# Reordering the first weight chunks, and a long convolution in three parts of channel blocks

## The chip, the cores and the metric

The kernel runs on all 8 cores of one Trainium2 chip. Each core computes 128 of the 1024 tokens with all weights, without talking to the others. The metric is the device time of the slowest core, in microseconds (us). Before the change three runs took 282.13, 282.56 and 282.61 us (median 282.56).

## The reference

One encoder layer with three parallel branches, fp32. With u = rmsnorm(x), D = 1024 and 12 x 1024 columns of `w_in`:

```
yb = val_b * sigmoid(gate_b)                        # "glu"
yb = causal_dwconv31(yb) + conv_b_b                 # the long convolution, per channel
yb = silu(layernorm(yb));  yb = (silu(z_b) * yb) @ w_out_b
ya = (silu(z_a) * b_a * causal_dwconv3(c_a * xin_a)) @ w_out_a
yx = (silu(z_x) * softmax(q k^T / sqrt(dh)) v) @ w_out_x      # k, v = rmsnorm(mem) @ w_kv
x  = x + (sigmoid(g_a)*ya + sigmoid(g_b)*yb + sigmoid(g_x)*yx) @ w_o
out = rmsnorm(x)
```

## The kernel before

**Weights.** The weights stream through the core as 72 chunks of 1 MB, `CHUNK_ORDER`, each 128 x 2048 numbers. A chunk is named (kind, n, h). SyncE (SP) issues their loads in this order into 10 slots (`RAW_SLOTS`); the load of chunk c waits until chunk c - 10 is done on TensorE (`chunk_done`). A few other loads stand at fixed places of the queue: `mem_cols` (1 MB) behind the first 8 chunks, `mem_rows` behind the first 20.

**Two kinds of chunk.** A chunk of gate, val, c_a or x_a (a "pair": two blocks of 128 channels) is multiplied as plain fp32, straight from its slot (`whole_pair`, L1091). Every other chunk is split into a high and a low half: ScalarE (ACT) rounds it into `w_hi` (L490, `round_to`, 4 slots), VectorE (DVE) computes `w_lo = raw - w_hi` in place (L750, `split_to`), and TensorE (PE) multiplies with `w_hi` first (L1058, L1059; for k L1103, L1104) and then with `w_lo` (L1064, L1110). These are "split chunks". Chunks of k hold 48 matmuls, all other split ones but v hold 12.

**Order of work.** Each engine's program is written out by hand. `past(c, ahead)` on ACT rounds all split chunks up to c + ahead, does the convolution work that `CHUNK_STEPS` gives to chunk c, and then waits until chunk c is done on PE. On DVE it splits up to c + ahead, adds the products that are there, does its own taps, and waits likewise. What uses the chunk's sum follows.

**Long convolution.** 31 taps on 8 blocks of 128 channels. ACT multiplies 24 taps (`multiply_taps`, one 128x128 ACTIVATE for a tap of a block: tap 0 into `conv_b`, L471; others into `tap_products`, L477); DVE adds a product of four blocks at a time (`add_products`, L723), and does the other 7 taps itself, multiply and add in one (`taps`, L738, one for a tap of a block). The work goes in two halves of four blocks. A half begins when its two glu pairs are there. `tap_products` has 4 slots of four blocks, so ACT may be four taps ahead of DVE's adds (`tap_added`). All of it must be done before `ln_sum` (L921), with which the layer norm of branch B begins; the softmax of branch X stands behind that on DVE.

**Later.** Chunks 0 to 19 hold gate, val, g_a, k and z_b; 20 to 35 z_a, b_a, c_a, x_a; 36 to 47 q, v, z_x; 48 to 71 the output projections and merge gates. TensorE turns `prob` (L1251) only once the four exponentials are done.

Of the kernel before, what the change touches and what calls it, by code (L numbers as in the profile page):

```python
# [53 lines left out]
def tiles(*kinds):  # L54
# [75 lines left out]
def build(nc, x_t, x_own, mem_t, mem, weights, params, final_g, out):  # L130
# [3 lines left out]
    with ctx:  # L134
# [320 lines left out]
        def _(act):  # L455
# [3 lines left out]
            def multiply_taps(count):  # L459

                for i in range(multiplied[0], min(multiplied[0] + count, CONV_HALVES * ACT_PRODUCTS)):
                    f, (tap, b) = i // ACT_PRODUCTS, divmod(i % ACT_PRODUCTS, HALF_KB)
                    c = f * HALF_KB + b
# [4 lines left out]
                    if tap == 0 and b == 0:  # L468
                        act.wait_ge(glu_done, (f + 1) * PAIRS // CONV_HALVES)
# [915 lines left out]
```

## Time and profile before

| | |
|---|---|
| median of 3 runs | 282.56 us |
| the profiled execution: its time, and the span of its slowest core | 282.33 us, 280.6 us |
| spans of the 8 cores | 278.0 to 280.6 us |
| PE busy (share of the span) | 265.4 us (95%) |
| DVE busy | 224.6 us (80%) |
| ACT busy | 213.1 us (76%) |
| mean granted TensorE clock | 0.985 to 0.990 of full |

Times of the trace count from the span's start. A busy PE is a modelled figure (matmuls are pipelined), so the start of one group of matmuls to the start of the next is the better measure. An idle time in brackets is the engine's wait just before a row, with what released it. The execution took 1.7 us longer than its slowest core's span.

### The profile page before, as it was taken

The page shows a single profiled execution, that of the slowest core. Times are in us where ns is not written, and L with a number is a line of the kernel's source. Part 1 is how long each engine was busy: PE and PEld are TensorE (multiplying, and loading weights), DVE is VectorE, ACT ScalarE, POOL GpSimd, SP SyncE. Part 2 cuts the span into 40 slices and gives each one's busy share as a digit, 9 for nine tenths or more (in the row PEclk, how much of TensorE's full clock was granted, in tenths as well). Part 3 has the DMA queues.
Part 4 walks back from the last instruction along what each step waited for, and adds up shares of the span by engine and source line. Part 5 has one row for each costly group of instructions (what it writes and reads, how often), then busy time and mean ns, then how long its engine had stood idle before and what let it go on. Part 6 is the DMA issues. An engine that isn't in the chain of part 4 may idle for free.

```text
span 280.6 us, 4160 instructions; the slowest of 8 cores (278.0 to 280.6 us)
## 1 busy us (share of the span) xinstructions
PE 265.4 (95%) x1554; PEld 232.5 (83%) x1554; DVE 224.6 (80%) x263; ACT 213.1 (76%) x349; POOL 0.7 (0%) x6
## 2 busy tenths in 40 slices
PE   7899998985999899999999999999999999999992
PEld 7799996865999799999999888888887888888892
DVE  0632417888994999999889999888959999999973
ACT  2333548969999999799998995459899887767363
POOL 0000000000000000000000000000000000000000
PEclk9999999997999999999999999999999999999997
DMA  6999999999999999999999996446989999999001
GB/s 159 312 309 334 335 332 341 336 335 347 343 325 339 335 338 328 339 317 352 326 333 335 343 320 250 154 150 207 300 264 294 297 311 343 320 348 303 13 0 75
DMA packets 11540, 80.24 MB, mean 286 GB/s; under 512 B 1280, under 2 KB 1408, under 8 KB 2048
## 3 DMA queue, kind: packets, MB, share of 16 engines
q1 hardware_dynamic: 11520, 79.98, 86.4%
q8 instruction: 12, 0.20, 0.4%
q14 instruction: 8, 0.07, 0.1%
HBM read 79.45 MB, written 0.52 MB: 285 GB/s over the span
## 4 chain that ended last, share of the span: by engine, by line
PE 50%; ACT 19%; DMA 11%; DVE 10%; issue 5%; SPq 3%; DVEq 0%; ACTq 0%
PE main L1064 12%; DMA raw<-weights 11%; PE main L1058 11%; PE main L1059 11%; PE main L1091 10%; ACT w_hi L490 7%; ACT tap_products L477 6%; DVE w_lo L750 5%; SPq L423 2%; PE turn L1116 1%; ACT conv_b L663 1%; DVE conv_b L723 1%; PE main L1132 1%; PE main L1126 1%; PE main L1127 1%
## 5 line engine op out<-in xcount | busy, mean ns | idle before, releaser
L750 DVE TENSOR_TENSOR w_lo<-raw,w_hi 128x2048 fp32r<-128x2048 f32 x56 | 126.9, 2283 | 23.2 <-ACT w_hi L490 23.2
L490 ACT ACTIVATE w_hi<-raw 128x2048 fp32r<-128x2048 f32 x56 | 106.0, 1907 | 15.1 <-DMA raw<-weights 8.5
L477 ACT ACTIVATE tap_products<-glu,param 128x128 f32<-128x128 f32 x184 | 57.5, 389 | 4.0 <-DVE conv_b L723 4.0
L1091 PEld LDWEIGHTS main<-u,raw 128*128 128x128 f32 x448 | 56.0, 190 | 1.0
L1091 PE MATMUL main<-u,raw 128*128 128x130 f32 (+1 forms) x448 | 56.5, 284 | 0.0
L1058 PE MATMUL main<-w_hi,u_hi 128*128 128x512 f32 x128 | 52.2, 408 | 1.4 <-ACT w_hi L490 1.4
L1059 PE MATMUL main<-w_hi,u_lo 128*128 128x512 f32 x128 | 50.5, 394 | 0.0
L1064 PE MATMUL main<-w_lo,u_hi 128*128 128x512 f32 x128 | 35.6, 399 | 1.7 <-DVE w_lo L750 1.7
L723 DVE TENSOR_TENSOR conv_b<-conv_b,tap_products 128x512 f32<-128x512 f32 x46 | 31.6, 686 | 3.7 <-DVE conv_b L723 2.6
L1064 PEld LDWEIGHTS main<-w_lo,u_hi 128*128 128x128 f32 x128 | 23.6, 188 | 9.1 <-DVE w_lo L750 3.7
L1058 PEld LDWEIGHTS main<-w_hi,u_hi 128*128 128x128 f32 x128 | 24.0, 188 | 6.7 <-ACT w_hi L490 1.3
L1059 PEld LDWEIGHTS main<-w_hi,u_lo 128*128 128x128 f32 x128 | 24.1, 188 | 4.8
L1103 PE MATMUL main<-mem_hi,w_hi 128*128 128x256 f32 x64 | 16.5, 296 | 3.8 <-ACT w_hi L490 3.8
L738 DVE SCALAR_TENSOR_TENSOR conv_b<-glu,param,conv_b 128x128 f32<-128x128 f32 x56 | 16.3, 346 | 1.5
L1103 PEld LDWEIGHTS main<-mem_hi,w_hi 128*128 128x128 f32 x64 | 13.0, 203 | 4.3 <-issue 4.2
L1104 PE MATMUL main<-mem_lo,w_hi 128*128 128x256 f32 x64 | 16.3, 293 | 0.0
L1104 PEld LDWEIGHTS main<-mem_lo,w_hi 128*128 128x128 f32 x64 | 13.1, 204 | 0.1
L1058 PE MATMUL main<-w_hi,mem_hi 128*128 128x512 f32 x32 | 12.8, 401 | 0.0
L1059 PE MATMUL main<-w_hi,mem_lo 128*128 128x512 f32 x32 | 12.6, 395 | 0.0
L1091 PE MATMUL main<-xt_gained,raw 128*128 128x158 f32 x64 | 8.9, 299 | 0.3 <-DMA raw<-weights 0.3
L1091 PEld LDWEIGHTS main<-xt_gained,raw 128*128 128x128 f32 x64 | 8.6, 190 | 0.5 <-DMA raw<-weights 0.5
L1064 PE MATMUL main<-w_lo,mem_hi 128*128 128x512 f32 x32 | 8.8, 395 | 0.0
(174 smaller groups left out, 316.6 us busy)
## 6 DMA issues: line engine op xcount, KB each, us to landing
raw<-weights SPq DMA_DIRECT2D x72, 1024.0 KB, 11.6
mem_cols<-mem_t SPq DMA_DIRECT2D x1, 1024.0 KB, 30.9
mem_rows<-mem SPq DMA_DIRECT2D x1, 1024.0 KB, 27.1
x_and_gains<-x_t SPq DMA_DIRECT2D x1, 640.0 KB, 6.4
x_res<-x_own SPq DMA_DIRECT2D x1, 512.0 KB, 9.4
final_gain<-final_g SPq DMA_DIRECT2D x1, 512.0 KB, 14.4
out<-out_rows SPq DMA_DIRECT2D x2, 256.0 KB, 2.2
param<-params SPq DMA_DIRECT2D x1, 148.0 KB, 14.3
```

Source lines behind the costliest of these rows:

```text
L423: sp.dma_start(raw[:, c % RAW_SLOTS, :], weights[c]).then_inc(raw_loaded[c % RAW_SLOTS], 16)
L477: act.activation(tap_products[:, g % PRODUCT_SLOTS, b, :], window, ACT.Copy, scale=weight).then_inc(tap_multiplied, 1)
L490: act.activation(w_hi[:, m % HI_SLOTS, :], raw[:, n % RAW_SLOTS, :], ACT.Copy).then_inc(hi_done, 1)
L723: dve.tensor_tensor(conv_b[:, rows, :], conv_b[:, rows, :], tap_products[:, g % PRODUCT_SLOTS, :, :], ALU.add).then_inc(tap_added, 1)
L738: dve.scalar_tensor_tensor(out=conv_b[:, c, :], in0=glu[:, c, ACT_TAPS + tap:ACT_TAPS + tap + TOK], scalar=param[:, at:at + 1], in1=conv_b ...
L750: dve.tensor_tensor(w_lo[:, n % RAW_SLOTS, :], raw[:, n % RAW_SLOTS, :], w_hi[:, m % HI_SLOTS, :].bitcast(F32), ALU.subtract).then_inc(lo_ ...
L1058: pe.matmul(into, rows_hi[:, at, rows], hi, start=at == 0, stop=False)
L1059: pe.matmul(into, rows_lo[:, at, rows], hi, start=False, stop=False)
L1064: last = pe.matmul(into, rows_hi[:, at, rows], lo, start=False, stop=at == KB - 1)
L1091: last = pe.matmul(into[:, b, :], raw[:, c % RAW_SLOTS, cols], rows[:, at, first:WIN], start=at == 0 and b == 0, stop=at == KB - 1 and b = ...
L1103: pe.matmul(into, hi, mem_hi[:, at, :], start=at == 0 and b % 2 == 0, stop=False)
L1104: pe.matmul(into, hi, mem_lo[:, at, :], start=False, stop=False)
```

## The change

The first 20 chunks come in another order: all eight of gate and val first (chunks 0 to 7), then g_a, k and z_b in turns. In the next stage z_a and c_a swap their first places. The programs of PE, ACT and DVE follow this order. The long convolution now goes in three parts, of 2, 2 and 4 channel blocks, each begun when its glu pairs are there, the first one with the very first pair. ACT now multiplies 22 taps and DVE does 9 (176 ACTIVATEs in place of 192; 72 taps on DVE in place of 56); DVE adds products 63 times in place of 46, 42 of them over two blocks (256 columns). How much of it is done at which chunk is set anew. `tap_products` keeps its size, as 8 slots of two blocks or 4 of four. The first product of a part waits until all adds of the part before are done.

```diff
-CHUNK_ORDER = ([("gate", 0, 0), ("val", 0, 0), ("gate", 0, 1), ("val", 0, 1), ("g_a", 0, 0),
...
+CHUNK_ORDER = (in_turns("gate", "val")
+               + [("g_a", 0, 0), ("g_a", 0, 1), ("k", 0, 0), ("g_a", 1, 0), ("k", 0, 1), ("g_a", 1, 1),
...
-ACT_TAPS = 24
-CONV_HALVES = 2
...
-CONV_FROM = CHUNK_AT["val", 0, 1]
-CHUNK_STEPS = {"gate": (11, 4), "val": (11, 4), "g_a": (3, 0), "z_b": (3, 0), "k": (8, 3), "c_a": (7, 3), "x_a": (7, 3),
-               "z_a": (2, 0), "b_a": (2, 0), "q": (3, 0), "v": (4, 2)}
+ACT_TAPS = 22
+PARTS = ((0, 2), (2, 4), (4, 8))
+PRODUCT_BLOCKS = 16
+
+CONV_FROM = CHUNK_AT["val", 0, 0]
+CHUNK_STEPS = {"c_a": (5, 4), "x_a": (5, 4), "z_a": (2, 0), "b_a": (2, 0), "z_b": (2, 0), "k": (6, 3), "q": (4, 0),
+               "v": (10, 5)}
+FIRST_STEPS = {("gate", 0, 1): (10, 3), ("val", 0, 1): (10, 3), ("gate", 1, 0): (10, 4), ("val", 1, 0): (8, 4),
+               ("gate", 1, 1): (8, 4), ("val", 1, 1): (2, 0), ("g_a", 1, 0): (2, 0), ("g_a", 1, 1): (2, 0)}
...
-                        if g >= PRODUCT_SLOTS and b == 0:
-                            act.wait_ge(tap_added, g - PRODUCT_SLOTS + 1)
+                        if c == first and tap > slots:
+                            act.wait_ge(tap_added, g - slots + 1)
+                        elif c == first and part:
+                            act.wait_ge(tap_added, part * ADDS)
...
+            mem_round(range(KB // 2))
+            gate_pair(3, 0)
+            mem_round(range(KB // 2, KB))
+            past(pair_at("val", 3), 1)
+            row_past("g_a", 0, 0, 1)
...
-            whole_pair("val", 1)
-            pe.wait_ge(u_lo_done, 1)
-            part("g_a", 0, 0)
             pe.wait_ge(gate_done, 1)
             whole_pair("gate", 2)
-            part("g_a", 0, 1)
             pe.wait_ge(glu_done, 1)
             whole_pair("val", 2)
```

The rows below show an engine's program, in its order. First ACT where chunk 8 is rounded (`w_hi` that waits for `raw_loaded8`). Before:

```order
L523 ACTIVATE gate<-main 128x316 [waits glu_done,chunk_done]
L490 ACTIVATE w_hi<-raw 128x2048 [waits raw_loaded8]
L477 ACTIVATE tap_products<-glu,param 128x128 x3
L540 ACTIVATE merged<-main 128x512 [waits chunk_done]
L477 ACTIVATE tap_products<-glu,param 128x128 x3
L477 ACTIVATE tap_products<-glu,param 128x128 [waits tap_added]
L477 ACTIVATE tap_products<-glu,param 128x128 x3
L477 ACTIVATE tap_products<-glu,param 128x128 [waits tap_added]
L477 ACTIVATE tap_products<-glu,param 128x128 x3
L490 ACTIVATE w_hi<-raw 128x2048 [waits raw_loaded0,chunk_done]
```

And now:

```order
L535 ACTIVATE gate<-main 128x316 [waits glu_done,chunk_done]
L542 ACTIVATE mem_hi<-mem_cols,mem_gains 128x256 [waits mem_gains_kept,mem_cols_loaded]
L542 ACTIVATE mem_hi<-mem_cols,mem_gains 128x256 x3
L502 ACTIVATE w_hi<-raw 128x2048 [waits raw_loaded8]
L489 ACTIVATE tap_products<-glu,param 128x128 [waits tap_added]
L489 ACTIVATE tap_products<-glu,param 128x128
L502 ACTIVATE w_hi<-raw 128x2048 [waits raw_loaded9,chunk_done]
L502 ACTIVATE w_hi<-raw 128x2048 [waits raw_loaded0,chunk_done]
L502 ACTIVATE w_hi<-raw 128x2048 [waits raw_loaded1]
L552 ACTIVATE merged<-main 128x512 [waits chunk_done]
```

The four roundings of `mem_hi` now stand ahead of chunk 8's `w_hi`, and the products behind it wait for `tap_added` ahead of the next `w_hi`.

DVE at the same place, the `w_lo` of chunk 8 and what surrounds it. Before:

```order
L750 TENSOR_TENSOR w_lo<-raw,w_hi 128x2048 [waits hi_done]
L738 SCALAR_TENSOR_TENSOR conv_b<-glu,param,conv_b 128x128 [waits conv_begun,chunk_done]
L738 SCALAR_TENSOR_TENSOR conv_b<-glu,param,conv_b 128x128 [waits conv_begun] x3
L750 TENSOR_TENSOR w_lo<-raw,w_hi 128x2048 [waits hi_done,chunk_done]
L723 TENSOR_TENSOR conv_b<-conv_b,tap_products 128x512 [waits conv_taps,tap_multiplied,conv_begun]
L723 TENSOR_TENSOR conv_b<-conv_b,tap_products 128x512 [waits tap_added,conv_taps,tap_multiplied,conv_begun]
```

And now:

```order
L816 SCALAR_TENSOR_TENSOR mem_lo<-mem_cols,mem_gains,mem_hi 128x256 [waits mem_hi_done,mem_gains_kept,chunk_done]
L816 SCALAR_TENSOR_TENSOR mem_lo<-mem_cols,mem_gains,mem_hi 128x256 [waits mem_hi_done] x3
L763 TENSOR_TENSOR w_lo<-raw,w_hi 128x2048 [waits hi_done]
L736 TENSOR_TENSOR conv_b<-conv_b,tap_products 128x256 [waits tap_added,conv_taps,tap_multiplied,conv_begun] x3
L809 TENSOR_TENSOR glu<-main,gate 128x316 [waits gate_done,chunk_done]
L763 TENSOR_TENSOR w_lo<-raw,w_hi 128x2048 [waits hi_done]
```

The three adds of 256 columns, the last of the first part, stand behind this `w_lo`.

DVE at the last two chunks ahead of `ln_sum`. Before:

```order
L766 TENSOR_TENSOR q_lo<-turn,q_hi 128x512 [waits q_hi_done,chunk_done]
L750 TENSOR_TENSOR w_lo<-raw,w_hi 128x2048 [waits hi_done]
L723 TENSOR_TENSOR conv_b<-conv_b,tap_products 128x512 [waits tap_added,conv_taps,tap_multiplied,conv_begun]
L738 SCALAR_TENSOR_TENSOR conv_b<-glu,param,conv_b 128x128 [waits tap_added,conv_taps,conv_begun] x2
L766 TENSOR_TENSOR v_lo<-main,v_hi 128x2x512 [waits v_hi_done,chunk_done]
L723 TENSOR_TENSOR conv_b<-conv_b,tap_products 128x512 [waits tap_added,conv_taps,tap_multiplied,conv_begun]
L921 TENSOR_REDUCE ln_sum<-conv_b 128x128 [waits conv_taps,tap_added]
```

And now:

```order
L779 TENSOR_TENSOR q_lo<-turn,q_hi 128x512 [waits q_hi_done,chunk_done]
L763 TENSOR_TENSOR w_lo<-raw,w_hi 128x2048 [waits hi_done]
L736 TENSOR_TENSOR conv_b<-conv_b,tap_products 128x512 [waits tap_added,conv_taps,tap_multiplied,conv_begun] x2
L751 SCALAR_TENSOR_TENSOR conv_b<-glu,param,conv_b 128x128 [waits tap_added,conv_taps,conv_begun] x5
L779 TENSOR_TENSOR v_lo<-main,v_hi 128x2x512 [waits v_hi_done,chunk_done]
L736 TENSOR_TENSOR conv_b<-conv_b,tap_products 128x512 [waits tap_added,conv_taps,tap_multiplied,conv_begun] x3
L934 TENSOR_REDUCE ln_sum<-conv_b 128x128 [waits conv_taps,tap_added]
```

The last chunk has two adds in place of one and five taps in place of two, and behind `v_lo` stand three adds in place of one. At the chunk before it the taps go from two to five too.

## Rows read from the trace of the kernel before

**Rows 1.** Busy us (x instructions) in two stretches; PEclk, DMA share, GB/s

```profile
60.00:80.00 20.00, 15.99 (x103) 14.44 (x102) 18.08 (x24) 18.24 (x35) 0.00 (x0) 0.91 1.00 342
100.00:120.00 20.00, 20.00 (x137) 18.16 (x137) 18.97 (x26) 18.21 (x44) 0.00 (x0) 1.00 1.00 335
```

**Rows 2.** PE in order of time: start, us, line, tile, count [idle <- releaser]

```profile
27.84 0.50 PE L1058 MATMUL main<-w_hi,u_hi 128*128 128x512 f32 x1
30.75 4.46 PE L1091 MATMUL main<-u,raw 128*128 128x158 f32 x32
34.94 0.50 PE L1058 MATMUL main<-w_hi,u_hi 128*128 128x512 f32 x1
...
66.18 0.55 PE L1103 MATMUL main<-mem_hi,w_hi 128*128 128x256 f32 x1 [3.81 <-ACT w_hi L490]
...
81.63 0.39 PE L1058 MATMUL main<-w_hi,u_hi 128*128 128x512 f32 x1
...
84.42 0.28 PE L1103 MATMUL main<-mem_hi,w_hi 128*128 128x256 f32 x1
...
90.02 0.39 PE L1058 MATMUL main<-w_hi,u_hi 128*128 128x512 f32 x1
```

**Rows 3.** Chain that ended last, z_a's first matmul: start, us, what

```profile
99.73 0.26 PE main L1058
```

**Rows 4.** PE in two stretches of 1 us; columns as in rows 1

```profile
66.00:67.00 1.00, 0.82 (x4) 0.50 0.98 352
70.00:71.00 1.00, 1.00 (x11) 1.00 0.96 319
```

**Rows 5.** ACT in order of time, 40 to 65 us

```profile
41.44 1.91 ACT L490 ACTIVATE w_hi<-raw 128x2048 fp32r<-128x2048 f32 x1 [3.73 <-DMA raw<-weights]
...
51.41 1.70 ACT L530 ACTIVATE mem_hi<-mem_cols,mem_gains 128x256 fp32r<-128x256 f32 x4
...
61.76 0.41 ACT L477 ACTIVATE tap_products<-glu,param 128x128 f32<-128x128 f32 x1 [2.44 <-DVE conv_b L723]
```

**Rows 6.** The page's costliest groups: busy us, mean ns | idle before, releaser

```profile
L750 DVE TENSOR_TENSOR w_lo<-raw,w_hi 128x2048 fp32r<-128x2048 f32 x56 | 126.9, 2283 | 23.2 <-ACT w_hi L490 23.2
L490 ACT ACTIVATE w_hi<-raw 128x2048 fp32r<-128x2048 f32 x56 | 106.0, 1907 | 15.1 <-DMA raw<-weights 8.5
L477 ACT ACTIVATE tap_products<-glu,param 128x128 f32<-128x128 f32 x184 | 57.5, 389 | 4.0 <-DVE conv_b L723 4.0
...
L723 DVE TENSOR_TENSOR conv_b<-conv_b,tap_products 128x512 f32<-128x512 f32 x46 | 31.6, 686 | 3.7 <-DVE conv_b L723 2.6
...
L738 DVE SCALAR_TENSOR_TENSOR conv_b<-glu,param,conv_b 128x128 f32<-128x128 f32 x56 | 16.3, 346 | 1.5
```

**Rows 7.** mem_cols: its issue on the SP queue, and issue to landing

```profile
7.70 1.49 SPq L431 DMA_DIRECT2D mem_cols<-mem_t  x1
...
mem_cols<-mem_t SPq DMA_DIRECT2D x1, 1024.0 KB, 30.9
```

**Rows 8.** DVE: a dependent add of 512 columns, and a product of 260

```profile
46.54 0.69 DVE L723 TENSOR_TENSOR conv_b<-conv_b,tap_products 128x512 f32<-128x512 f32 x1 [0.20 <-DVE conv_b L723]
...
115.26 0.42 DVE L822 TENSOR_TENSOR cx<-main,c_rows 128x260 f32<-128x260 f32 x1
```

**Rows 9.** DVE around the end of the long convolution

```profile
176.55 1.23 DVE L766 TENSOR_TENSOR v_lo<-main,v_hi 128x1024 fp32r<-128x1024 f32 x1 [1.55 <-ACT v_hi L640]
...
178.41 2.00 DVE L921 TENSOR_REDUCE ln_sum<-conv_b 128x128 f32<-128x1024 f32 x1
```

**Rows 10.** ACT in order of time, 165 to 189 us

```profile
169.87 0.60 ACT L623 ACTIVATE q_hi<-turn 128x512 fp32r<-128x512 f32 x1 [1.36 <-PE main L1064]
...
175.42 1.03 ACT L640 ACTIVATE v_hi<-main 128x1024 fp32r<-128x1024 f32 x1 [1.99 <-PE main L1064]
...
188.07 0.50 ACT L645 ACTIVATE prob<-prob,stat 128x256 f32<-128x256 f32 x1
```

**Rows 11.** PE: turning prob, and its next idle time

```profile
189.47 1.03 PE L1251 MATMUL turn<-ident,prob 128*128 128x128 f32 x8
...
216.24 1.20 PE L1064 MATMUL main<-w_lo,u_hi 128*128 128x512 f32 x4 [0.31 <-DVE w_lo L750]
```

More of the change, by code:

```diff
@@ L459, in multiply_taps @@
             def multiply_taps(count):
-                for i in range(multiplied[0], min(multiplied[0] + count, CONV_HALVES * ACT_PRODUCTS)):
-                    f, (tap, b) = i // ACT_PRODUCTS, divmod(i % ACT_PRODUCTS, HALF_KB)
-                    c = f * HALF_KB + b
+                for i in range(multiplied[0], min(multiplied[0] + count, len(ACT_PRODUCTS))):
+                    part, tap, c = ACT_PRODUCTS[i]
+                    first, end = PARTS[part]
                     weight = param[:, PC_CONV_B + tap * KB + c:PC_CONV_B + tap * KB + c + 1]
@@ L467, in multiply_taps @@
                         act.wait_ge(param_loaded, 16)
-                    if tap == 0 and b == 0:
-                        act.wait_ge(glu_done, (f + 1) * PAIRS // CONV_HALVES)
+                    if tap == 0 and c == first:
+                        act.wait_ge(glu_done, end // PAIR)
                     if tap == 0:
@@ L640, in _ @@
             act.activation(v_hi[:, :, half(0)], two_banks("v", 0), ACT.Copy).then_inc(v_hi_done, 1)
[L641 removed]
+            assert multiplied[0] == len(ACT_PRODUCTS), multiplied
             row_past("v", 1, 0, 3)
@@ L709, in add_products @@
             def add_products(products):
-                while added[0] < CONV_HALVES * ADDS:
+                while added[0] < len(PARTS) * ADDS:
                     g = added[0]
-                    f, tap = g // ADDS, g % ADDS + 1
-                    if f * ACT_PRODUCTS + (tap + 1) * HALF_KB > products:
+                    part, tap = g // ADDS, g % ADDS + 1
+                    first, end = PARTS[part]
+                    if first * ACT_TAPS + (tap + 1) * (end - first) > products:
                         break
-                    rows = slice(f * HALF_KB, (f + 1) * HALF_KB)
-                    dve.wait_ge(conv_begun, (f + 1) * HALF_KB)
-                    dve.wait_ge(tap_multiplied, (g + 1) * HALF_KB)
+                    at = product_slot(part, tap)
+                    dve.wait_ge(conv_begun, end)
+                    dve.wait_ge(tap_multiplied, first * ADDS + tap * (end - first))
                     if g:
@@ L1170, in _ @@
             key_part(0, 0)
-            part("z_b", 0, 1)
+            part("g_a", 1, 0)
             key_part(0, 1)
-            pe.wait_ge(g_a_done, 2)
-            part("z_b", 1, 0)
+            part("g_a", 1, 1)
+            pe.wait_ge(g_a_done, 1)
+            part("z_b", 0, 0)
             pe.wait_ge(gate_done, PAIRS)
```

150 lines of the change are left out of this document (73 added, 77 removed).

## The prediction

> **What bounds the kernel now.** I read the windows of busy time first. From 60 to 80 us PE has work for 16.0 of 20 us while ACT and DVE are busy for over 90%; from 100 to 120 us PE is busy throughout, and the DMA engines are at 1.00 in both [rows 1]. So before 100 us PE waits for the two engines that split the weights, and after it PE sets the pace. The PE timeline puts a size on that. A split chunk of 12 matmuls takes 2.8 us from start to start (81.63 to 84.42), a pair 4.2 (30.75 to 34.94), a chunk of k 5.6 (84.42 to 90.02) [rows 2]. From 27.84 us to z_a's first matmul at 99.73 [rows 2, 3] PE does four pairs, eight short split chunks and four of k: 16.8 + 22.4 + 22.4 = 61.6 us of work in 71.9 us. 10.3 us are lost. The largest piece is the wait of 3.81 us for k's first `w_hi` [rows 2]. ACT was late there because it had waited 2.44 us for a free product slot, which DVE had not emptied [rows 5]. The clock windows show what the wait brought besides: granted 0.50 (the 1.2 GHz level of 1.2 and 2.4) in the microsecond after it, 1.00 again by 70 us [rows 4].
>
> The late end I read in the DVE and ACT timelines. DVE ends the long convolution at 178.41 us, where `ln_sum` starts [rows 9], and the softmax stands behind that in its queue. ACT's exponentials end at about 188.7 (188.07 + 0.50, and a short read of the sum), and PE starts to turn `prob` at 189.47: a cover of 0.8 us. At 216.24 PE already waits 0.31 us for `w_lo` [rows 10, 11]. A later `ln_sum` is therefore paid almost in full.
>
> **The change, the early part.** PE's work is the same, only its order differs, so what counts is how much it still loses before z_a. The last four pairs need no splitting. The last of their chunks stands ahead of `mem_cols` (1 MB, 3.1 us) in the stream, so it lands near 38.6 - 3.1 = 35.5 us at the latest [rows 7, 1], and PE wants it at 40.4. They now run from 27.84 to 27.84 + 16.8 = 44.6 us without a wait. Then comes g_a.
>
> - Its `w_hi` (chunk 8, there at 41.44 [rows 5]) stands on ACT behind both halves of `mem_hi`. `mem_cols` lands at 7.70 + 30.9 = 38.6 us [rows 7]. From there ACT does four roundings (1.6, from 1.70 for four [rows 5]), eight products (2.4 at 0.30; 57.5 / 184 is 0.31 [rows 6]), a sigmoid (0.4) and four roundings (1.6): 44.6. With 1.9 for `w_hi` [rows 6] it is 46.5. PE loses 1.9.
> - `w_lo` takes DVE 2.3 [rows 6], until 48.8; PE's eight matmuls with `w_hi` end at 46.5 + 1.9 = 48.4. 0.4 lost, and the chunk ends at 49.7.
> - ACT's next instruction is the first product of part two, which waits for all adds of part one. The last three of them stand on DVE behind that `w_lo`. A dependent add starts 0.20 us after the end of the one before; for 256 columns I take the 0.42 of a product of 260 [rows 8]: 0.62 each, 48.8 + 1.9 = 50.7. Two products (0.6) and chunk 9's `w_hi` (1.9) follow: 53.2. PE has waited since 49.7, and loses 3.5. `w_lo` comes 0.4 after the `w_hi` matmuls again.
>
> That is 6.2 us, 6.5 with 0.3 for changes between kinds of matmul (27.84 to 30.75 is 2.91, not 2.8 [rows 2]). z_a then starts at 27.84 + 61.6 + 6.5 = 95.9 in place of 99.73: **3.8 us gained**.
>
> This holds if nothing else stops PE until then. ACT has from 53 to 96 us eleven `w_hi` (21.0), 36 products (11.2) and about 5 of other work: 37 of 43 us. DVE has eleven `w_lo` (25.1), 18 adds (11.2), 12 taps (16.3 / 56 = 0.29 each [rows 6], 3.5) and two `k_lo` like the `v_lo` of 1.23 [rows 9]: 42 of 43 us. That is full, but the two start ahead: walked through chunk by chunk, each `w_lo` comes 2 us or more before its matmuls. If an add of 256 columns cost as much as one of 512 (0.69 + 0.20), 18 x 0.27 = 4.9 us more would use that margin up and PE would wait 1 to 3 us at the end of the stage. If its fixed part vanished (half of 0.89, 0.45), PE would gain nothing more but 0.5 us in the bullet above. I take 0.62, since 260 columns is nearest.
>
> The Trainium skill speaks against the narrow adds: VectorE: DVE Perf Modes, section on the TRN2 errata, says SBUF operations pay a fixed cost per instruction and advises tiles of at least 512 elements. By it 42 adds of two blocks do the work of 21 and pay that part twice. The row of 260 columns (0.42 against 0.69 for 512) agrees. By the rule alone the stage would be a loss; by the sum its cost lies under PE's work.
>
> From z_a to x_a PE was the bound. ACT has 56 products in place of 72, DVE 13 adds in place of 18 for 8 more taps, so both are lighter (5.0 us; 4.0 - 2.3 = 1.7 us), with PE as cover: **nothing**. The loads: chunk 8 lands at 41.4, and twelve chunks and `mem_rows` later, at 3.1 us per MB (335 GB/s [rows 1]), chunk 20 at 82; PE needs it at 95.9 less 4.2 for the split. From there both advance at one pace as before, so this lead of 10 us stays.
>
> **The late part.** From the last place where DVE waited for PE before q, the order shows one add and eight taps more ahead of `v_lo`: 0.6 + 2.3 = 2.9 us, against an idle time of 1.55 [rows 9]. 1.4 us late. ACT has 16 products more in the q and v chunks (4.8 us) against idle times of 1.36 and 1.99 [rows 10]: 1.45 late, beside the former and not on top of it. Behind `v_lo` stand three adds in place of one, each dependent on the last: 2 x 0.89 = 1.8. `ln_sum` starts 3.2 us later against PE, the exponentials end 3.2 later, PE waits 2.4 ahead of turning `prob`, and the other 0.8 comes at the `w_lo` waits up to 216 us, where there was no cover: **3.2 us lost**. Bounds: 0, if `v_hi` and the softmax had cover that I don't see; 4.8 + 1.8 = 6.6, if none of the added work of ACT falls in its idle time.
>
> **Sum.** 282.33 (the profiled execution's own time: span 280.6 and 1.7 around it) - 3.8 + 3.2 = 281.7. The median of the runs is 0.23 above that execution, so 281.9 against 282.56.
>
> **Rivals.**
> - *The clock falls.* PE now waits 1.9, 0.4 and 3.5 us within 10 us; 3.81 us halved the clock before [rows 4]. For it: the waits come close together. Against: none is as long. It cost, from 66.18 to 73.25, 7.07 less 5.6 = 1.5 us. 283.4. The Trainium skill (TensorE: Matmul & The Clock Gate, Part 1) says that idleness returns the array to half rate and activity releases it; which of the two these gaps count as, only the run shows.
> - *The late work is covered.* 0 of the 3.2 is paid: 278.7. For it: PE is busy throughout there. Against: the 0.31 at 216, and ACT and DVE waiting for each other all the way.
> - *Slower: the late work isn't absorbed at all.* In the q and v chunks ACT's products and DVE's adds wait for each other over four slots; if ACT enters the q chunks without time to spare, its 4.8 us stay whole, `v_hi` comes 4.8 late, and `ln_sum` 6.6: 282.56 - 3.8 + 6.6 = 285.4. It decides from 3.9 us on; against it speak the 1.36 and 1.99 us of idle time.
> - *The early gain isn't there*, since DVE, full from 53 to 96 us, holds PE up by 3 us: 284.9. Against: the margins above.
>
> **How the numbers follow.** Main case 0.52, clock 0.19, covered 0.12, slower rival 0.11, no early gain 0.06. 0.2% is 0.56 us, about what a measurement of this kernel tells from no change: 282.0 to 283.1. The main case has an error of some 1.2 us and splits 0.60 faster, 0.28 same, 0.12 slower; the clock case 0.15, 0.30, 0.55; the covered case is faster, the last two slower. That makes 0.31 + 0.03 + 0.12 = 0.46 faster, 0.15 + 0.05 = 0.20 same, and 0.34 slower. The range takes the main case's own 280.0 to 283.8 and reaches to the covered case and half way to the slow ones: 279.0 to 285.0.
>
> **What would show it.** Right: z_a's first matmul near 96 us; two waits of PE near 44.6 and 50 us, the second released by a `w_hi` that stood behind products waiting for adds; `ln_sum` starting some 3 us later after the end of chunk v (0,1); a wait of over 2 us at the turning of `prob`. Wrong: z_a above 98 (splitting holds PE up again, or the clock row reads 0.50 near 53 us); no wait at `prob`; or waits for DMA between 96 and 147 us.

## The result: slower by half a per cent

The median of the changed kernel is 284.22 us against 282.63 for the one before (six runs each, taken together); the ratio of the comparable runs is 1.0052 with an interval of 1.0027 to 1.0077. Forecast were 281.9 against 282.56, faster with a chance of 0.46. The time lies inside the range of 279.0 to 285.0, the direction was wrong. One of the six executions took 313.51 us, with one die granted 0.81 to 0.82 of the clock, and is left out of the ratio. The profiled execution took 284.42 us.

The head of the page after:

```profile
span 282.6 us, 4232 instructions; the slowest of 8 cores (279.7 to 282.6 us)
PE 266.1 (94%) x1554; PEld 232.6 (82%) x1554; DVE 229.7 (81%) x296; ACT 208.7 (74%) x333; POOL 0.7 (0%) x6
```

PE has nearly as much to do as before (266.1 and 265.4 us, modelled), so most of the 2.0 us of span are waiting. In short, the early gain came as forecast, DVE lost its lead over PE in the middle, and the late work then cost more than its own length. The PE timeline of the changed kernel, core 4, by its larger waits, the start of the stage of z_a, and the turns on which the rest of the text hangs:

```profile
46.03 0.47 PE L1071 MATMUL main<-w_hi,u_hi 128*128 128x512 f32 x1 [0.65 <-ACT w_hi L502]
...
52.38 0.50 PE L1071 MATMUL main<-w_hi,u_hi 128*128 128x512 f32 x1 [2.91 <-ACT w_hi L502]
...
95.97 0.40 PE L1071 MATMUL main<-w_hi,u_hi 128*128 128x512 f32 x1
...
143.41 0.60 PE L1129 MATMUL turn<-ident,gated_z_a 128*128 128x128 f32 x4
150.22 0.60 PE L1129 MATMUL turn<-ident,gated_z_a 128*128 128x128 f32 x4
157.75 0.66 PE L1129 MATMUL turn<-ident,q_rows 128*128 128x128 f32 x4 [0.87 <-ACT q_rows L641]
...
182.58 0.49 PE L1257 MATMUL turn<-ln_sum,ones 128*128 128x128 f32 x2 [1.31 <-DVE ln_sum L934]
190.82 1.09 PE L1264 MATMUL turn<-ident,prob 128*128 128x128 f32 x8 [2.15 <-ACT prob L657]
```

What answers to rows 2 and 3: z_a starts at 95.97 in place of 99.73, the forecast 95.9; the wait of 3.81 us for k is gone, and one of 2.91 stands at 52.38. What answers to rows 11: `prob` was turned at 189.47 without a wait, now at 190.82 after one of 2.15, and two new waits stand before it.

The early mechanism is to be read on DVE and ACT, where it happened as described: three adds, each 0.20 us after the last, stand behind `w_lo`, ACT's first two products of part two wait for them, and two `w_hi` stand behind those products.

```profile
45.92 2.29 DVE L763 TENSOR_TENSOR w_lo<-raw,w_hi 128x2048 fp32r<-128x2048 f32 x1 [0.62 <-ACT w_hi L502]
48.13 0.42 DVE L736 TENSOR_TENSOR conv_b<-conv_b,tap_products 128x256 f32<-128x256 f32 x1
48.75 0.42 DVE L736 TENSOR_TENSOR conv_b<-conv_b,tap_products 128x256 f32<-128x256 f32 x1 [0.20 <-DVE conv_b L736]
49.37 0.42 DVE L736 TENSOR_TENSOR conv_b<-conv_b,tap_products 128x256 f32<-128x256 f32 x1 [0.20 <-DVE conv_b L736]
...
49.83 0.69 ACT L489 ACTIVATE tap_products<-glu,param 128x128 f32<-128x128 f32 x2 [3.94 <-DVE conv_b L736]
50.43 3.69 ACT L502 ACTIVATE w_hi<-raw 128x2048 fp32r<-128x2048 f32 x2
```

One microsecond of PE, core 4 (columns as in rows 4), shows that TensorE was granted half the clock after the wait (1.00 again by 57 us):

```profile
54.00:55.00 1.00, 1.00 (x4) 0.50 0.88 254
```

**Two distances that locate the loss.** The same instruction is found on every core, so distances between engines say more than times from the start. The first is DVE's lead over PE near 140 us: from the RECIPROCAL of `stat` to the first turn of `gated_z_a`. The second is how far `ln_sum` starts behind the second turn of `gated_z_a`. DVE's rows after, which answer to rows 9:

```profile
140.14 0.17 DVE L822 RECIPROCAL stat<-stat 128x2 f32<-128x2 f32 x1 [1.51 <-ACT stat L621]
...
176.98 1.21 DVE L779 TENSOR_TENSOR v_lo<-main,v_hi 128x1024 fp32r<-128x1024 f32 x1
...
180.61 1.91 DVE L934 TENSOR_REDUCE ln_sum<-conv_b 128x128 f32<-128x1024 f32 x1
```

The lead is 143.41 - 140.14 = 3.27 us, and `ln_sum` stands 180.61 - 150.22 = 30.39 behind the turn. Before, the lead was 147.04 - 140.86 = 6.18, and `ln_sum` stood 178.41 - 153.85 = 24.56 behind, and both numbers are the same to 0.01 us on all eight cores:

```profile
140.86 0.17 DVE L809 RECIPROCAL stat<-stat 128x2 f32<-128x2 f32 x1 [0.87 <-PE main L1064]
...
147.04 0.60 PE L1116 MATMUL turn<-ident,gated_z_a 128*128 128x128 f32 x4
153.85 0.60 PE L1116 MATMUL turn<-ident,gated_z_a 128*128 128x128 f32 x4
```

So PE came to the turn 3.63 us earlier, DVE only 0.72, and `ln_sum` was 2.20 later: of PE's gain 5.8 us were asked back where 3.2 had been reckoned. Both distances on the cores of the changed kernel, with ACT's waits for loads from 96 to 150 us. The second column counts the waits that the profile ascribes to a load. The third adds those for chunks 26 and 36, which it ascribes to "issue" or to PE, though each ended within 0.1 us of its chunk's landing.

| core after | waits named as loads | with chunks 26 and 36 | lead of DVE | `ln_sum` behind the turn | late waits of PE |
|---|---|---|---|---|---|
| 2 | 1.9 | 2.9 | 5.99 | 27.68 | 2.15 |
| 1 | 2.7 | 3.8 | 5.85 | 27.82 | 2.16 |
| 6 | 3.6 | 7.3 | 5.38 | 28.29 | 2.51 |
| 5 | 4.2 | 8.1 | 5.20 | 28.47 | 2.67 |
| 7 | 4.9 | 7.9 | 4.99 | 28.67 | 2.86 |
| 3 | 5.6 | 9.2 | 4.18 | 29.50 | 3.45 |
| 4 | 5.0 | 10.2 | 3.27 | 30.39 | 4.33 |
| 0 | 5.5 | 10.3 | 3.31 | 30.36 | 4.30 |

On every core `ln_sum` stands 33.67 us less the lead behind the turn, to 0.01 us, since DVE takes the same time from the RECIPROCAL to `ln_sum` on all of them. With the whole lead of before, 6.18, that leaves 27.49. The change thus has two late prices: 27.49 - 24.56 = 2.93 us everywhere, and 0.2 to 2.9 more where ACT waited for loads. What core 4 waits for, from 96 to 150 us (in total, times, longest); the second and third row are the waits for chunks 36 and 26:

```profile
ACT w_hi L502 <- DMA raw<-weights: 5.0, 4, 2.1
ACT w_hi L502 <- PE main L1104: 2.8, 1, 2.8
ACT w_hi L502 <- issue: 2.5, 1, 2.5
```

Before, no core but one waited for a load in that stretch, and that one for 0.75 us.

Theory at this point: the late amounts cost the 2.93, lost lead the rest, and the early order still has one avoidable wait that halves the clock. Rivals: rounding so far ahead is the fault (ACT could round less far ahead), or the amounts as such are harmless.

### The profile page after: what moved, and what is told of

It is laid out like the page before. It is cut to its first block, busy times and chain, and to the rows that moved or that the text cites. A ratio compares the mean times of both kernels' runs of the same rounds, so it can differ in the third digit from the quotient of the medians.

```text
span 282.6 us, 4232 instructions; the slowest of 8 cores (279.7 to 282.6 us)
## 1 busy us (share of the span) xinstructions
PE 266.1 (94%) x1554; PEld 232.6 (82%) x1554; DVE 229.7 (81%) x296; ACT 208.7 (74%) x333; POOL 0.7 (0%) x6
## 4 chain that ended last, share of the span: by engine, by line
PE 61%; DVE 16%; ACT 10%; issue 7%; DMA 3%; DVEq 0%; SPq 0%; ACTq 0%
PE main L1104 17%; PE main L1077 12%; PE main L1071 11%; PE main L1072 11%; DVE w_lo L763 8%; DMA raw<-weights 3%; ACT w_hi L502 3%; DVE conv_b L736 3%; PE main L1117 3%; PE main L1123 3%; PE main L1116 3%; ACT tap_products L489 2%; ACT mem_hi L542 1%; DVE conv_b L751 1%; ACT conv_b L675 1%
## 5 line engine op out<-in xcount | busy, mean ns | idle before, releaser
L489 ACT ACTIVATE tap_products<-glu,param 128x128 f32<-128x128 f32 x168 | 52.5, 389 | 5.4 <-DVE conv_b L736 4.4
L1104 PE MATMUL main<-u,raw 128*128 128x130 f32 (+1 forms) x448 | 55.8, 284 | 0.0
L1072 PE MATMUL main<-w_hi,u_lo 128*128 128x512 f32 x128 | 51.1, 399 | 0.0
L736 DVE TENSOR_TENSOR conv_b<-conv_b,tap_products 128x256 f32<-128x256 f32 (+1 forms) x63 | 32.2, 510 | 15.4 <-ACT tap_products L489 7.3
L1077 PEld LDWEIGHTS main<-w_lo,u_hi 128*128 128x128 f32 x128 | 24.4, 192 | 7.3 <-DVE w_lo L763 1.3
L751 DVE SCALAR_TENSOR_TENSOR conv_b<-glu,param,conv_b 128x128 f32<-128x128 f32 x72 | 20.6, 347 | 2.8 <-ACT conv_b L480 1.1
L1117 PE MATMUL main<-mem_lo,w_hi 128*128 128x256 f32 x64 | 15.1, 279 | 0.0
L1116 PE MATMUL main<-mem_hi,w_hi 128*128 128x256 f32 x64 | 15.1, 279 | 0.0
L1116 PEld LDWEIGHTS main<-mem_hi,w_hi 128*128 128x128 f32 x64 | 12.0, 188 | 0.2
L1117 PEld LDWEIGHTS main<-mem_lo,w_hi 128*128 128x128 f32 x64 | 12.0, 188 | 0.2
```

Of the source, the lines that this page charges most:

```text
L489: act.activation(tap_products[:, product_slot(part, tap) + c - first, :], window, ACT.Copy, scale=weight).then_inc(tap_multiplied, 1)
L736: dve.tensor_tensor(conv_b[:, first:end, :], conv_b[:, first:end, :], tap_products[:, at:at + end - first, :], ALU.add).then_inc(tap_added, 1)
L751: dve.scalar_tensor_tensor(out=conv_b[:, c, :], in0=glu[:, c, tap:tap + TOK], scalar=param[:, at:at + 1], in1=conv_b[:, c, :], op0=ALU.mul ...
L1072: pe.matmul(into, rows_lo[:, at, rows], hi, start=False, stop=False)
L1077: last = pe.matmul(into, rows_hi[:, at, rows], lo, start=False, stop=at == KB - 1)
L1104: last = pe.matmul(into[:, b, :], raw[:, c % RAW_SLOTS, cols], rows[:, at, first:WIN], start=at == 0 and b == 0, stop=at == KB - 1 and b = ...
```

## Experiments

Each run was timed beside the kernel before on its own chip; ratios are to that. Chips differed. Two of them granted TensorE 0.81 of the clock for most of the time on most cores (before took 303.35 and 300.41 us there), and on the cores so slowed PE had no late wait above 0.9 us to remove. The verdicts below therefore rest on the full-clock chips (before 281.6 to 282.5 us). In the first eight expectations, theory S is that the early gain is eaten because ACT and DVE, which wait for loads five chunks ahead, come no earlier with PE: less rounding ahead should then help, and a still earlier PE should not.

### The late amounts alone, in the kernel before

```diff
-               ... "c_a": (7, 3), "x_a": (7, 3), "z_a": (2, 0), "b_a": (2, 0), "q": (3, 0), "v": (4, 2)}
+               ... "c_a": (5, 2), "x_a": (5, 2), "z_a": (2, 0), "b_a": (2, 0), "q": (4, 0), "v": (10, 5)}
```

> The kernel before with only the late amounts of the change: c_a and x_a chunks with 5 products and 2 taps in place of 7 and 3, q with 4 products in place of 3, v with 10 and 5 in place of 4 and 2. Theory L (the late part of my sum was sized rightly at 3.2 us, the missed term is that ACT and DVE come to the q chunks with less lead over PE): ln_sum starts 3 us later against the turn of gated_z_a than in the kernel before, PE waits some 2.2 us at the turning of prob, time 1.009 to 1.012 of before. Theory M (the late amounts themselves cost nearly 6 us of lead, whatever stands ahead of them): ln_sum 5 us or more later against that turn, PE waits at q_rows, at the mean and at prob, time 1.015 or more. Rival C (the lighter c_a and x_a chunks give back what the late chunks take): within 0.3% of before.

Measured: 286.68 us, ratio 1.0151 (1.0129 to 1.0172), 4.2 us. Its PE and DVE timelines, core 4:

```profile
141.38 0.17 DVE L809 RECIPROCAL stat<-stat 128x2 f32<-128x2 f32 x1 [1.20 <-PE main L1064]
147.56 0.60 PE L1116 MATMUL turn<-ident,gated_z_a 128*128 128x128 f32 x4
154.37 0.60 PE L1116 MATMUL turn<-ident,gated_z_a 128*128 128x128 f32 x4
...
182.56 1.97 DVE L921 TENSOR_REDUCE ln_sum<-conv_b 128x128 f32<-128x1024 f32 x1
...
184.59 0.49 PE L1244 MATMUL turn<-ln_sum,ones 128*128 128x128 f32 x2 [0.26 <-DVE ln_sum L921]
192.83 1.51 PE L1251 MATMUL turn<-ident,prob 128*128 128x128 f32 x8 [2.15 <-ACT prob L645]
```

The lead is 6.18 as before on every core, `ln_sum` stands 28.19 behind the turn, 3.63 more than before. PE's late waits are 2.4 us, near theory L's 2.2. The time is what theory M had, but not for M's reason, as `ln_sum` did not come 5 us later: on five of the eight cores the clock was halved after the wait at `prob` (for 3.4 us at 0.50, 1.7 us of work lost), which L had left out. Rival C falls: the lighter c_a and x_a chunks gave nothing back.

### The two products that hold up `w_hi`

```diff
-               ("gate", 1, 1): (8, 4), ("val", 1, 1): (2, 0), ("g_a", 1, 0): (2, 0), ...
+               ("gate", 1, 1): (8, 4), ("g_a", 0, 1): (2, 0), ("g_a", 1, 0): (2, 0), ...
```

> The changed kernel with the first two products of part two moved behind the w_hi of chunks 9 to 11. At 0.86 of the clock it won back 0.8%, all that was lost. At full clock theory S: the early gain of PE grows by 3.5 to 4.5 us, but ACT and DVE stay tied to the stream, 283.6-284.4 us. A theory in which PE's early gain passes on: 280 us.

> The changed kernel, but the first two products of the second part are done at chunk g_a (0,1) in place of val (1,1), so ACT no longer stands still for DVE's adds between the w_hi of chunks 8 and 9. The early wait of PE (2.9 us, and about 1.5 us at half clock behind it) goes: z_a's first matmul 3.5 to 4.5 us earlier, near 92 us. Theory S: nothing of it reaches the end, since ACT and DVE are tied to the stream: 283.6-284.4 us. Rival W, or any theory in which an early gain of PE passes on: 280 us.

Measured: 281.16 us, 0.9981 (0.9965 to 0.9998), and 303.47, 0.9997 (0.9973 to 1.0021), on a chip at 0.81. At full clock the wait of 2.91 is gone, 1.12 for `w_lo` stands at 51.39 on core 2, and the clock stays whole until 180 us on all eight cores:

```profile
139.00 0.60 PE L1129 MATMUL turn<-ident,gated_z_a 128*128 128x128 f32 x4
...
178.70 0.49 PE L1257 MATMUL turn<-ln_sum,ones 128*128 128x128 f32 x2 [1.32 <-DVE ln_sum L934]
186.94 1.09 PE L1264 MATMUL turn<-ident,prob 128*128 128x128 f32 x8 [2.15 <-ACT prob L657]
```

PE is at the turn at 138.4 to 139.8 us on the eight cores (after: 141.1 to 144.8), and 0.7% of the time went with it. The expectation that ACT's and DVE's lead would eat all of this failed. On average over the cores PE came to the turn 4.0 us earlier than in the changed kernel and DVE to the RECIPROCAL 3.2, so the lead fell by 0.8 and `ln_sum` stands 28.5 to 30.9 behind. That lead again follows ACT's waits for loads (counted as in the third column above): 5.14 us on the core with 8.4 us of them, 2.76 on the one with 10.6. The loads ran at 338 to 339 GB/s here, faster than in the changed kernel's profile.

### Rounding less far ahead

```diff
-            def row_past(kind, n, h, ahead=5):
+            def row_past(kind, n, h, ahead=3):
...
-                past(pair_at("c_a", j), 5)
+                past(pair_at("c_a", j), 3)
```

and the same 3 for the first three x_a pairs.

> The changed kernel, but in the stage of z_a, c_a, x_a and b_a ACT rounds weights only 3 chunks ahead, not 5. Theory S (the stream): in the changed kernel PE's 3.8 us of early gain never reached ACT and DVE, because ACT waits at each of these chunks for one 5 further in the stream, which lands 16.4 us after its issue (11.4 before), and the stream runs at full rate. With 3 ahead that wait goes, DVE comes to the q chunks 2 to 3 us earlier, ln_sum starts 2 to 3 us earlier, and the time falls from about 284 to 281.3-282.2 us. Rival W (the work): the late chain is long because of its own added products and adds, whatever came before; then 284 +- 0.5. Rival R: less rounding ahead makes PE wait for w_hi instead; then above 284.5.

> The changed kernel with ACT rounding 3 chunks ahead in place of 5 from z_a to x_a, again, since the first four runs fell on a chip that grants TensorE only 0.85 to 0.87 of its clock (there the kernel before takes 303 us, PE is busy all the way and covers what ACT and DVE do late). At full clock theory S (ACT is tied to the stream) still says 281.3-282.2 us; theory W (the late work alone) 284 +- 0.5.

Measured: 305.57 us, 1.0079 (1.0056 to 1.0103), and at full clock 285.21, 1.0124 (1.0103 to 1.0145), worse than the changed kernel. DVE, core 7:

```profile
138.08 0.16 DVE L822 RECIPROCAL stat<-stat 128x2 f32<-128x2 f32 x1
...
176.44 1.22 DVE L779 TENSOR_TENSOR v_lo<-main,v_hi 128x1024 fp32r<-128x1024 f32 x1
180.08 1.91 DVE L934 TENSOR_REDUCE ln_sum<-conv_b 128x128 f32<-128x1024 f32 x1
```

ACT waits for no load any more, and the lead is 5.6 us on all cores. But from the RECIPROCAL to `v_lo` it now takes 38.36 us in place of 36.84: ten `w_hi` start in that stretch in place of eight, roundings that had been done ahead. `ln_sum` ends up 29.6 behind the turn. The lead was bought with the very work that uses it up, and my theory of the idle stretch as something to shorten fell. It is something to fill.

### The late amounts taken back, roughly

```diff
-CHUNK_STEPS = {"c_a": (5, 4), "x_a": (5, 4), ... "q": (4, 0), "v": (10, 5)}
+CHUNK_STEPS = {"c_a": (7, 5), "x_a": (7, 5), ... "q": (3, 0), "v": (4, 1)}
```

This alone, then with the shorter rounding ahead, then with the two products moved as well:

> The changed kernel, with the products of the long convolution spread over the late chunks as in the kernel before: c_a and x_a 7 products and 5 taps each, q 3, v 4 and 1 (in place of 5 and 4, 4, 10 and 5). Theory S: DVE and ACT idle 11 and 10 us in the z_a to x_a stage, so work moved there is free, and the q and v chunks lose about 2.5 us of adds and taps in front of ln_sum and ACT 16 products: ln_sum 2 to 3 us earlier, 281.2-282.2 us. Rival W expects the same or more, 3.2 us: 280.8. If idle time there were no room (the products come late with the stream), 284 +- 0.5.

> Both edits at once. Theory S: neither the stream nor the late work holds ACT and DVE, so PE's early gain of 3.8 us is kept: 282.6 - 3.8 = 278.8, between 278.3 and 280. Rival W: the ahead edit adds nothing to the late one: 281.

> The changed kernel with 3 chunks ahead and the late products spread as before (c_a, x_a 7 and 5, q 3, v 4 and 1). At full clock theory S: 278.3-280 us, all of PE's early gain kept. Theory W: 281. On a chip of 0.86: 305.6 as in the first run of it.

> All three edits on the changed kernel. Theory S: 3.8 us of early gain plus 3.5 to 4.5, if the stream, at full rate until 165 us, can feed it: its lead over PE is 14 us at z_a and shrinks to 10, the split needs 4.2, so it can: 276-278 us. If the stream is the next bound: 278-279.5, no better than both edits without the third. At 0.86: 303.

Measured: 305.70 us, 1.0075 (1.0047 to 1.0104); 305.62, 1.0064 (1.0033 to 1.0096); at full clock 1.0112 (1.0074 to 1.0150) for the second, from two executions of 284.09 and 285.19 us; and 281.49, 0.9994 (0.9971 to 1.0017) for all three together. The PE timeline of the second at full clock, core 0:

```profile
152.80 0.66 PE L1129 MATMUL turn<-ident,gated_z_a 128*128 128x128 f32 x4 [1.36 <-DVE gated_z_a L852]
161.95 0.66 PE L1129 MATMUL turn<-ident,q_rows 128*128 128x128 f32 x4 [2.43 <-ACT q_rows L641]
```

No wait is left at `prob`, but 3.8 us of others. The amounts had been put, 5 taps a chunk, into the last x_a chunks, right ahead of `gated_z_a`: DVE's lead at the RECIPROCAL is 144.47 - 142.65 = 1.8. Theory S, which had asked for 278.3 to 280 and 276 to 278 us at full clock, fails here too. Taking work from one tight place to another changes the name of the wait.

### The late amounts put where the idle time is

ACT and DVE are busy for 43.77 and 42.94 of the 54 us from 96 to 150 after, and 51.11 and 50.38 before. Most of the idle time lies before 125 us (7.3 of ACT's 10.2 us, 6.8 of DVE's 11.1), in the first z_a and c_a chunks.

```diff
-CHUNK_STEPS = {"c_a": (5, 4), "x_a": (5, 4), "z_a": (2, 0), ... "q": (4, 0), "v": (10, 5)}
+CHUNK_STEPS = {"c_a": (6, 4), "x_a": (6, 3), "z_a": (4, 2), ... "q": (3, 0), "v": (4, 3)}
```

> The changed kernel with products and taps moved from the q and v chunks into the stage where ACT and DVE have idle time: z_a (4, 2), c_a (6, 4), x_a (6, 3), q (3, 0), v (4, 3). Theory T (what moves the end is work that stands behind the idle stretch; put into it, it is free): no wait at prob over 1 us, waits at the turns under 1.5 us in all, time 0.993 to 0.998 of before. Rival U (any work moved ahead comes back as another wait, as the 3.8 us at the turns of gated_z_a and q_rows did): 1.003 or more.

> The same amounts as the run before this one, and the first two products of part two moved from the last val chunk's step to the one of g_a (0,1), so that no w_hi stands behind them. Theory T: early waits of PE under 2.5 us, no clock fall near 53 us, late waits under 1.5 us in all: 0.983 to 0.990 of before. Rival U: 0.997 to 1.001, like the version with the late amounts unchanged.

> As before this one, but the work goes nearer to the end of the stage: z_a (2, 2), c_a (7, 4), x_a (7, 3). Theory T says that place matters: what stands in the x_a chunks is met by PE's turn of gated_z_a, so this is 0.5 to 2 us slower than the version with z_a (4, 2), and has a wait at that turn. Rival U: no difference between the two.

Measured: 280.33 us, 0.9928 (0.9905 to 0.9951); with the two products moved 279.83, 0.9913 (0.9886 to 0.9940); with more of the work in c_a and x_a and less in z_a 280.82, 0.9947 (0.9932 to 0.9962). The first alone, core 4:

```profile
144.97 0.60 PE L1129 MATMUL turn<-ident,gated_z_a 128*128 128x128 f32 x4
151.78 0.60 PE L1129 MATMUL turn<-ident,gated_z_a 128*128 128x128 f32 x4
...
176.34 2.01 DVE L934 TENSOR_REDUCE ln_sum<-conv_b 128x128 f32<-128x1024 f32 x1
```

`ln_sum` stands 24.56 behind the turn, as before the change, on six of the eight cores, and PE's late waits before 200 us are zero on seven. The edit touches nothing of the early order, and turns a kernel that loses 0.5% into one that gains 0.7% (each against the kernel before on its own chip). Theory T holds for it, rival U does not. The lead of DVE is no longer whole here (3.2 to 6.2 us), but with less late work it does not have to be. The second run gave less than T asked (0.983 to 0.990): PE came to the first turn 1.5 to 5.8 us earlier still, core by core, but stood at the second for `gated_z_a` on seven of them. Core 0, where the wait named "issue" again ends with a chunk's landing (26):

```profile
96.82 1.91 ACT L502 ACTIVATE w_hi<-raw 128x2048 fp32r<-128x2048 f32 x1 [2.92 <-DMA raw<-weights]
103.92 1.91 ACT L502 ACTIVATE w_hi<-raw 128x2048 fp32r<-128x2048 f32 x1 [4.02 <-issue]
...
140.84 0.17 DVE L822 RECIPROCAL stat<-stat 128x2 f32<-128x2 f32 x1 [0.93 <-ACT stat L621]
...
150.18 1.12 PE L1129 MATMUL turn<-ident,gated_z_a 128*128 128x128 f32 x4 [3.17 <-DVE gated_z_a L852]
```

The third was 0.3% slower than the second, in T's sense, but the intervals overlap.

### One load moved

```diff
-            for c in range(8, 20):
+            for c in range(8, 31):
                 load(c)
             sp.dma_start(mem_rows[:], mem).then_inc(mem_rows_loaded, 16)
-            for c in range(20, CHUNKS - 8):
+            for c in range(31, CHUNKS - 8):
```

> The version with both the products spread and the two products of part two moved, and mem_rows (1 MB, read only at 124 us) loaded behind chunk 30 in place of chunk 19, so that chunks 20 to 30 land 3.2 us earlier. Theory D (from 96 to 120 us ACT, and behind it DVE, wait for loads that come 3.2 us apart whatever PE does; that is why the earlier PE then waits for gated_z_a): ACT's waits for loads from 96 to 120 us fall from 8 us to under 4, the wait of 1 to 3 us for gated_z_a gets 1.5 us shorter or goes, time 0.4 to 0.9% below that version (0.982 to 0.988 of before). Rival W (it is the work itself that is too much there, the waits for loads are idle time without a price): same wait, within 0.2% of that version (0.990 to 0.993).

> The changed kernel with only that load moved. Theory D: ACT and DVE come to the last c_a and x_a chunks up to 2 us earlier, ln_sum comes up to 2 us earlier against the turn of gated_z_a (28.4 to 29 us behind it in place of 30.4), the waits at q_rows and the mean go, the one of 2.15 at prob stays: 0.999 to 1.003 of before. Rival W: no change against the changed kernel, 1.004 to 1.007.

> The version with products spread only (no late wait of PE left in it) with that load moved. Both theories: ACT and DVE come earlier, but PE doesn't wait for them there, so the time stays within 0.2% of that version (0.991 to 0.995 of before). If it is 0.4% faster or more, something else than the waits named here is paid.

Measured, at a mean granted clock of 0.89 on most cores: 295.37 us (no ratio), 299.84 with 0.9978 (0.9966 to 0.9990), and 298.84 with 0.9945 (0.9923 to 0.9966). On the cores at 0.89 PE doesn't wait at the turns, so these runs tell nothing of the theories, and the third, a control, says no more than that it lies in its range. They were repeated at full clock:

> The same kernel as the changed one with only mem_rows loaded behind chunk 30. Theory D at full clock: ln_sum 28.4 to 29 us behind the second group of turns of gated_z_a in place of 30.4, 0.999 to 1.003 of before. Rival W: 30.4 as in the changed kernel, 1.004 to 1.007.

> The same kernel as the version with products spread, two products moved and mem_rows loaded behind chunk 30, since the chip of the run before granted TensorE only 0.89. On two cores that kept the full clock it had spans of 275.8 and 272.9 us and no wait for gated_z_a over 0.5. Theory D: 0.982 to 0.988 of before, waits for gated_z_a under 1 us on most cores. Rival W: 0.990 to 0.993, waits of 1 to 3 us there.

> The version with products spread and two products moved, mem_rows where it was, for comparison on the same chip: 0.989 to 0.994 of before by both theories; the difference to the version with the later load is what the load's place is worth (D: 0.4 to 0.9%, W: under 0.2%).

Measured: the changed kernel with the load moved 282.08 us, 1.0016 (1.0001 to 1.0031); the version with products spread and moved, and the load moved, 277.26, 0.9851 (0.9836 to 0.9866); the same with the load in its old place 276.57, 0.9818 (0.9798 to 0.9839). The first, core 0:

```profile
138.43 0.17 DVE L822 RECIPROCAL stat<-stat 128x2 f32<-128x2 f32 x1 [0.68 <-PE main L1077]
144.60 0.60 PE L1129 MATMUL turn<-ident,gated_z_a 128*128 128x128 f32 x4
151.42 0.60 PE L1129 MATMUL turn<-ident,gated_z_a 128*128 128x128 f32 x4
...
178.91 1.99 DVE L934 TENSOR_REDUCE ln_sum<-conv_b 128x128 f32<-128x1024 f32 x1
...
189.19 1.09 PE L1264 MATMUL turn<-ident,prob 128*128 128x128 f32 x8 [1.98 <-ACT prob L657]
```

With the loads early the lead is 6.17 or 6.18 on all eight cores, `ln_sum` is 27.49 behind on all eight (theory D had asked for 28.4 to 29, so it did more than expected), and one wait is left, at `prob`. This is the changed kernel's late price without the loads: 2.93 us.

How much of that is the load's place and how much the chip is not separated, as the changed kernel itself did not run on this chip. The loads ran at 337 to 340 GB/s here from 60 to 150 us, and at 332 to 336 in the changed kernel's profile. Chunk 35, ahead of which `mem_rows` stands in either place, landed at 126.8 us here (mean of the cores, the same with both places) and at 130.1 there. For chunks 20 to 30 the place adds some 3 us to that. The version with both edits ran on two chips as the same kernel: 0.9913 and a lead of -0.8 to 2.2 us where its loads ran at 333 to 336 GB/s, 0.9818 and 2.7 to 4.6 here. And between the two places of the load on this one chip there was no gain and 0.3% loss (the intervals just touch), so rival W was nearer than D. ACT's wait only moved behind the load in its new place (core 4):

```profile
119.25 1.92 ACT L502 ACTIVATE w_hi<-raw 128x2048 fp32r<-128x2048 f32 x1 [3.76 <-DMA raw<-weights]
```

The best kernel is thus the changed one with products spread and the two products moved: 279.83 us against 282.45 on one chip, 276.57 against 281.64 on another.

## Why the forecast was wrong, by its own steps

**The early part: 95.9 forecast, 95.97 measured, partly by errors that cancel.** The place and the cause of both waits were right. `w_hi` of chunk 8 came at 43.99 and not at 44.6, and PE ended its pairs at 45.4 and not at 44.6, so the first wait was 0.65 and not 1.9. The second was 2.91, not 3.5. Those 1.8 us came back as the half clock, which the main case had left out and the rival priced at 1.5; it was seen on seven of the eight cores (not on core 0), for 3.4 us on five of them (1.7 us of work lost) and for 6.8 on cores 1 and 2. In the kernel before it fell on all eight cores too, behind the wait of 3.81. Taken over the cores, PE reaches the first turn at 143.0 on average, before at 145.7: 2.7 us gained, where the two slowest cores show 3.6. The Trainium skill's page TensorE: Matmul & The Clock Gate, Part 1, has idleness returning the array to half rate. The trace agrees, with 0.50 granted after a wait of 2.91. The Trainium skill's page VectorE: DVE Perf Modes, section on the TRN2 errata, advises tiles of at least 512 elements. The adds of 256 columns took 0.42 and 0.20 between them, as reckoned, so they do pay the fixed part more often. It cost PE nothing in this stage: no core has a wait of 0.25 us or more from 57 to 95.5 us.

**z_a to x_a, "nothing" and "this lead of 10 us stays": this step failed.** PE was indeed the bound. But the loads did not come earlier with it. SP's queue had the DMA engines at 1.00 before and after [rows 1 for before], and the stream went on at its own 3.2 us per chunk, so what PE gained was taken from the stream's lead. Chunk 30, before (core 7) and after (core 4), by its issue and the time from there to its landing:

```profile
102.59 0.33 SPq L423 DMA_DIRECT2D raw<-weights  x1
raw<-weights SPq DMA_DIRECT2D x1, 1024.0 KB, 11.6
98.96 0.33 SPq L432 DMA_DIRECT2D raw<-weights  x1
raw<-weights SPq DMA_DIRECT2D x1, 1024.0 KB, 16.2
```

It is issued 3.6 us earlier and lands at 115.2, not earlier than the 114.2 of before. The median time from a load's issue to its landing from 96 to 150 us shows the queue filling up, before and then after:

```profile
raw<-weights SPq DMA_DIRECT2D x16, 1024.0 KB, 11.3
```

```profile
raw<-weights SPq DMA_DIRECT2D x17, 1024.0 KB, 16.3
```

I had compared the landing of chunk 20 with PE's need of it, where 10 us are left. The one that wants a chunk first is ACT, five chunks ahead, which is 16 us of the stream. Before, chunk 20 had landed 17.5 us ahead of PE's start on it (82.2 and 99.73), after only 13.2 (82.8 and 95.97). That cost 0.2 to 2.9 us of DVE's lead, 2.9 on the slowest core; the table by cores, the run with two products moved and the one with the load moved carry this. The prediction's own sign of being wrong, waits for DMA between 96 and 147 us, had named the place.

**The late part, "3.2 us later against PE": the term was right, not what it costs.** With the full lead `ln_sum` is 2.93 us later against the turn: 1.15 up to `v_lo` (1.4 forecast) and 1.78 behind it (1.8 forecast). In the kernel before with the amounts alone it is 3.63. On cores 1 and 2, with nearly the whole lead and no half clock there, the time from the second turn to the end is 3.2 and 3.0 us longer than before, as reckoned. The wait at `prob` was put at 2.4 and measured 2.0 to 2.15; the further 0.8 came to 0.4 on cores 1 to 4 and to nothing on the others. But the sum stopped there. On the slowest core the lost lead adds 0.87 and 1.31 of waits, which had no cover left. On cores 0, 5, 6 and 7 the wait at `prob` halved the clock for 3.4 us (on 5, 6 and 7 for the second time), so there the delay cost more than its own length. From the second turn to the end the changed kernel's slowest core takes 5.6 us more than before: 4.33 of late waits and 0.41 more of small ones up to the end; 0.9 is spread over many rows, and I can't say what it is.

**The rivals.** "The clock falls" had the right event on seven cores and left out a second one, at `prob`, on four; the slowest core had only the first. "The late work isn't absorbed at all", 285.4, had the direction, but its mechanism isn't what happened: `v_lo` came 1.15 us later and not 4.8, so the products did fall into idle time, and it is DVE's lead that was missing. The fourth, that DVE holds PE up early, was nearest in time with 284.9 and is refuted by the start of z_a at 95.97: that nearness is chance.

What stays open: how much of the changed kernel's own loss on its chip was loads (the repeat ran on a chip with faster ones), and why rounding less far ahead, and the amounts taken back roughly, cost 0.6 to 0.8% at 0.81 of the clock too, where PE had no late wait above 0.8 us; those runs had the early wait of 2.0 us, and the fall to 0.50 after it on 11 of their 24 core traces, but there is no profile of the kernel before from that chip to set beside them.

## What to carry to other kernels

When PE gets ahead early, ask of each engine and of the load queue whether it gets ahead as well. The stream here, with the DMA engines at 1.00, didn't, and the engine that needs a chunk first is the one that prepares it, not the one that multiplies. Measure leads between engines at fixed instructions, on all cores: here they agreed to 0.01 us between the cores of the kernel before, and their spread in the changed one pointed at the loads. A wait that the profile ascribes to an engine or to nothing can still be one for a load: compare its end with the landing. Work with slack belongs into the stretch in which the engines idle, ahead of the last tight place; moving it from one tight place to the next only renames the wait.

## What the runs showed of the chip

- In the 13 profiles at full clock a wait of PE of 3.8 us was followed by the half clock on 16 of 16 core traces, one of 2.9 at chunk 9 on 35 of 40 (changed kernel, less rounding ahead, both edits, products spread, load moved), one of 2.4 at `q_rows` on 9 of 16, one of 2.14 to 2.17 at `prob` on 14 of 32, one of 1.9 to 2.0 on 3 of 14, and one of 0.8 to 1.8 on none of 134. Each fall lasted 3.4 us, or 6.8 where it began 0.7 us or more before the wait had ended.
- Two of the five chips of the experiments granted TensorE 0.81 for most of the time on most of their cores: the kernel before took 300 to 303 us there, and the ratio of a change differed from that at full clock (1.0079 and 1.0124 for less rounding ahead).
- Two chips whose weight loads differ by 1% in rate (333 to 336, and 337 to 340 GB/s) differ by 1% in what the same edits are worth (0.9913 and 0.9818), though PE is busy for some 95% of the time.
